# A two-block float32 model on one core: scan products of a chunk issued together, inverse roots spread as a rounded pair, decay sums of the step sizes later

### What does this kernel compute?

```python
def ssd_scan(xs, dt, A, Bm, Cm):            # 8 groups of 4 heads, chunks of 128 tokens
    def step(state, inp):
        x_c, a_c, B_c, C_c = inp
        cum = jnp.cumsum(a_c, axis=1)
        cum_t = jnp.moveaxis(cum, 1, -1)
        seg = cum_t[..., :, None] - cum_t[..., None, :]
        decay = jnp.exp(jnp.where(causal, seg, -jnp.inf))
        cb = jnp.einsum('bign,bjgn->bgij', C_c, B_c)
        y_intra = jnp.einsum('bgij,bghij,bjghp->bighp', cb, decay, x_c)
        y_inter = jnp.einsum('bign,bghpn->bighp', C_c, state) * jnp.exp(cum)[..., None]
        last = cum[:, -1]
        w_end = jnp.exp(last[:, None] - cum)
        new_state = state * jnp.exp(last)[..., None, None] + jnp.einsum(
            'bjgn,bjgh,bjghp->bghpn', B_c, w_end, x_c)
        return new_state, y_intra + y_inter
    ...

def gated_group_rms_norm(y, z, w, groups):  # groups = 8, of 256 channels
    g = y.astype(jnp.float32) * jax.nn.silu(z.astype(jnp.float32))
    gs = g.reshape(*g.shape[:-1], groups, -1)
    gs = gs * lax.rsqrt(jnp.mean(jnp.square(gs), axis=-1, keepdims=True) + EPS)
    return (gs.reshape(g.shape) * w.astype(jnp.float32)).astype(y.dtype)
```

### What was edited?

Three edits. First, in `ssd(g)`, the products of a chunk are issued in one step: at step 10c + 12 the output of chunk c, the new state of chunk c, and then the decay sums, the turned inputs and the exponent rows of chunk c + 1; the steps of ScalarE and VectorE are moved to fit. Second, `y_spread` does two products in the rounded form, on the high part of the inverse roots (rounded by ScalarE) and on the rest (by VectorE), with a rounded copy of the needed identity columns as the stationary operand, where one float32 product stood. Third, the decay sums in `dt_steps` stand at step 19 where they stood at step 16.

```diff
+    nrmh = region(64, *((f"nrmh{i}", [P, T], F32R) for i in range(2)))
+    nrml = region(68, *((f"nrml{i}", [P, T], F32R) for i in range(2)))
+    idr, = region(72, ("idr", [P, 4], F32R))
...
 # TensorE, dt_steps
-                if s == 16:
+                if s == 19:
                     pe.wait_ge(s_modc, 8)
                     pe.wait_ge(s_hb, 8)
                     pe.wait_ge(s_dtv, 5)
...
 # TensorE, ssd(g)
             for s in range(48):
                 for c in range(NC):
-                    if s == 10 * c:
-                        decay_sums(c)
-                    if s == 10 * c + 1:
-                        turned(c)
-                    if s == 10 * c + 2 and c > 0:
-                        exp_rows(c)
-                    if s == 10 * c + 8 and c < NC - 1:
-                        state_new(c)
                     if s == 10 * c + 12:
                         output(c)
+                        if c < NC - 1:
+                            state_new(c)
+                for c in range(NC):
+                    if s == 10 * c + 2:
+                        decay_sums(c)
+                        turned(c)
+                        if c > 0:
+                            exp_rows(c)
                 yield
...
 # TensorE, y_spread
-            pe.matmul(BK[7][:, :], ident[:, 32 * (g % 4):32 * (g % 4) + 1].to_broadcast([P, P]), nrm[g // 4][:, :],
-                      start=True, stop=True).then_inc(s_ysp, 1)
+            if i == 0:
+                pe.wait_ge(s_idr, 1)
+            row = idr[:, g % 4:g % 4 + 1].to_broadcast([P, P])
+            pe.matmul(BK[7][:, :], row, nrmh[g // 4][:, :], start=True, stop=False)
+            pe.matmul(BK[7][:, :], row, nrml[g // 4][:, :], start=False, stop=True).then_inc(s_ysp, 1)
...
 # ScalarE, ssd(g)
-                    if s == 10 * c + 1:
+                    if s == 10 * c + 3:
                         decays(c, 0)
-                    if s == 10 * c + 2:
+                        natural(c)
+                    if s == 10 * c + 4:
                         decays(c, 1)
-                    if s == 10 * c + 3:
-                        natural(c)
...
+        def y_inv_hi(b):
+            act.wait_ge(s_sgq, 8)
+            act.wait_ge(s_yinv, b + 1)
+            act.activation(nrmh[b][:, :], nrm[b][:, :], ACTF.Copy).then_inc(s_yhi, 1)
...
+                if kind == "ga" and m in (2, 4):
+                    y_inv_hi(m // 2 - 1)
...
 # VectorE, ssd(g)
-                    if s == 10 * c + 10 and c < NC - 1:
+                    if s == 10 * c + 13 and c < NC - 1:
                         state_next(c)
...
-            own(e) if i < 3 else e.then_inc(s_yrec, 1)
+            own(e) if i < 3 else e.then_inc(s_yinv, 1)
+
+        def y_inv_lo(b):
+            v.wait_ge(s_yhi, b + 1)
+            v.tensor_tensor(nrml[b][:, :], nrm[b][:, :], nrmh[b][:, :].bitcast(F32),
+                            ALU.subtract).then_inc(s_yrec, 1)
...
+            if q == 8:
+                v.tensor_copy(idr[:, :], ident[:, :].rearrange("p (a b) -> p a b", b=32)[:, :, 0]).then_inc(s_idr, 1)
+            if q in (11, 12):
+                y_inv_lo(q - 11)
```

More of the change, by code:

```diff
@@ L238, in build_program @@
     s_ysq, s_ysum, s_yrt, s_yrec, s_ysp, s_yn = (sem(n) for n in ("s_ysq", "s_ysum", "s_yroot", "s_yrec", "s_yspread", "s_yn"))
+    s_yinv, s_yhi, s_idr = sem("s_yinv"), sem("s_yinv_hi"), sem("s_id_rounded")
     s_vg, s_vt, s_v = sem("s_vg"), sem("s_v_turned"), sem("s_v")
```

### What does the profiler show before the change?

One profiled execution on the slowest core, in us unless ns is written; L12 is line 12 of the kernel. 1 busy time (PEld: TensorE's weight loads), 2 busy tenths in 40 slices (PEclk: granted clock), 3 DMA queues, 4 the chain that ended last, 5 costly groups with the idle time before them and its releaser, 6 DMA issues.

```text
span 1490.1 us, 25626 instructions
## 1 busy us (share of the span) xinstructions
PE 1452.9 (98%) x10224; PEld 1153.0 (77%) x10224; DVE 878.1 (59%) x1220; ACT 619.3 (42%) x962; POOL 196.0 (13%) x233
## 2 busy tenths in 40 slices
PE   5999999999999999999999999999999999999897
PEld 4777777777788877788887888888887777777676
DVE  3587777767545654874646442244444876666736
ACT  4464444544555522332224431133323444453534
POOL 0000000000007788840003200000000000000000
PEclk7999999999999999999999999999999999999999
DMA  9432222222245565543332333333333211111111
GB/s 306 123 85 71 72 71 74 69 80 76 71 114 155 150 176 163 163 118 94 99 100 71 99 99 99 99 88 98 98 100 84 77 53 44 49 54 42 49 43 57
DMA packets 263980, 142.89 MB, mean 96 GB/s; under 512 B 4869, under 2 KB 261946, under 8 KB 263866
## 3 DMA queue, kind: packets, MB, share of 16 engines
q1 hardware_dynamic: 263866, 141.26, 33.3%
HBM read 139.14 MB, written 2.10 MB: 95 GB/s over the span
## 4 chain that ended last, share of the span: by engine, by line
PE 91%; DVE 5%; ACT 1%; issue 1%; DMA 1%; SPq 0%; DVEq 0%; ACTq 0%
PE PS L592 25%; PE PS L594 24%; PE PS L593 23%; PE PS L804 1%; PE PS L1074 1%; PE PS L1090 1%; DVE Hl L1843 1%; PE PS L768 1%; PE PS L809 1%; PE PS L788 1%; PE PS L1082 1%; PE PS L663 1%; PE PS L1030 1%; PE PS L971 1%; PE PS L778 1%
## 5 line engine op out<-in xcount | busy, mean ns | idle before, releaser
L592 PE MATMUL PS<-Hh,whi 128*128 128x512 f32 x1226 | 515.4, 420 | 2.7 <-DVE Hl L1843 2.3
L594 PE MATMUL PS<-Hh,wlo 128*128 128x512 f32 x1226 | 479.6, 391 | 0.0
L593 PE MATMUL PS<-Hl,whi 128*128 128x512 f32 x1226 | 479.1, 391 | 0.0
L1831 DVE TENSOR_TENSOR wlo<-raw,whi 128x1024 fp32r<-128x1024 f32 (+1 forms) x211 | 280.1, 1327 | 112.5 <-ACT whi L1269 111.9
L1269 ACT ACTIVATE whi<-raw 128x1024 fp32r<-128x1024 f32 (+1 forms) x211 | 221.8, 1051 | 149.0 <-PE PS L594 146.2
L592 PEld LDWEIGHTS PS<-Hh,whi 128*128 128x128 f32 x1226 | 230.7, 188 | 65.1 <-issue 19.3
L594 PEld LDWEIGHTS PS<-Hh,wlo 128*128 128x128 f32 x1226 | 230.4, 188 | 49.9
L593 PEld LDWEIGHTS PS<-Hl,whi 128*128 128x128 f32 x1226 | 231.3, 189 | 46.1 <-issue 7.0
L490 POOL TENSOR_TENSOR mbuf<-mbuf,cact 128x1024 f32<-128x1024 f32 x32 | 62.2, 1945 | 448.5 <-DMA mbuf<-in_w_mod_dram 448.5
L592 PE MATMUL PS<-YBh,whi 128*128 128x512 f32 x256 | 99.6, 389 | 0.0
L593 PE MATMUL PS<-YBl,whi 128*128 128x512 f32 x256 | 99.6, 389 | 0.0
(11 more groups left out here) (420 smaller groups left out, 1819.6 us busy)
## 6 DMA issues: line engine op xcount, KB each, us to landing
raw<-in_w_in_dram SPq DMA_DIRECT2D x106, 512.0 KB, 4.0
raw<-in_w_ff_dram SPq DMA_DIRECT2D x64, 512.0 KB, 4.1
mbuf<-in_w_mod_dram SPq DMA_DIRECT2D x32, 512.0 KB, 4.0
wm<-in_w_mod_dram SPq DMA_DIRECT2D x8, 1024.0 KB, 9.8
raw<-in_w_branch_ssm_dram SPq DMA_DIRECT2D x16, 512.0 KB, 4.1
raw<-in_w_out_dram SPq DMA_DIRECT2D x10, 512.0 KB, 4.2
raw<-in_w_branch_gm_dram SPq DMA_DIRECT2D x8, 512.0 KB, 4.2
raw<-in_w_out_dram SPq DMA_DIRECT2D x6, 448.0 KB, 3.8
```

Source lines behind the costliest of these rows:

```text
L592: pe.matmul(bank[:, :], whi[s][:, k, :], xh[:, kk, :], start=kk == 0, stop=False)
L593: pe.matmul(bank[:, :], whi[s][:, k, :], xl[:, kk, :], start=False, stop=False)
L594: last = pe.matmul(bank[:, :], wlo[s][:, k, :], xh[:, kk, :], start=False, stop=t == end - 1 and k == (order or range(kt))[-1])
L1831: v.tensor_tensor(wlo[s][:, 0:kt, :], raw[s][:, 0:kt, :], whi[s][:, 0:kt, :].bitcast(F32), ALU.subtract).then_inc(s_wlo, 1)
```

### What were the times without the change?

| | |
|---|---|
| median of three runs | 1491.4 us (1491.22 to 1493.42) |
| profiled execution | 1491.28 us, span 1490.1 us |
| PE busy | 1452.9 us, 98% of the span |
| DVE busy | 878.1 us, 59% |
| ACT busy | 619.3 us, 42% |
| chain that ended last | PE 91%, DVE 5%, ACT 1%, issue 1%, DMA 1% |
| granted TensorE clock, mean | 0.988 |

### What happened to the run time?

Change in run time: -0.44%.

The changed kernel takes 1486.41 us (median of four runs, 1484.56 to 1487.02); the kernel before took 1492.41 us beside it (1491.22 to 1494.73). The ratio is 0.9956, with a 95% interval of 0.9945 to 0.9968: 6.0 us faster, about 0.4%, and 4.8 to 8.2 us by the interval.

A forecast was written before the change was run, and what follows sets the result against it. The prediction took TensorE, busy 98% of the span, to bound the kernel in all three places. It summed 1.6 + 3.4 + 2 = 7 us, all on the path, to 1484.6 us, range 1481.0 to 1489.0.

The forecast's parts named there:

- 1.6 us for the decay sums: Decay sums' wait for VectorE: issued three channel steps later, they find their operand ready, so the 1.6 us wait goes.
- 3.4 us for the spreads: Eight spreads: two rounded products (0.46 us) replace 0.94 us on PE; exit delay stays, 0.42 us saved each, 3.4 us.
- 2 us for the joined scan: Scan products: same work when joined, but fewer boundaries with the large products; 2 us saved, between 0 and 5.
- the claim that its consequence is hidden: After the moved decay sums: ScalarE gets the sums about 0.4 us later, which should be hidden.
- some 80 returns to the large product: Scan: each return costs about 0.05 to 0.1 us; half counted as saved, since semaphore waits now stand between short products.
- The way to the other side: Joined scan: late inputs delay a weight split or scan operand 0.3 us in 32 chunks, 10 us, 1494.5 us; slower 0.06.

### Why the prediction came out right, and which of its steps did not

The prediction summed three savings on TensorE's path, 1.6 us for the decay sums, 3.4 us for the spreads and 2 us for the joined scan, to 7 us and 1484.6 us (7 us off the 1491.4 us of before would be 1484.4 us). Measured were 1486.41 us, 6.0 us less than the kernel before beside it. The direction held, as did TensorE as the bound and, within 1 us, the sum; two steps were wrong in mechanism. Below, the lead of a kernel over the kernel before is read by pairing the 5040 large products of two traces in order and taking the difference of their starts.

**Main cause: the spreads.** The largest part of the gain is the eight float32 products of 512 columns that became two rounded products each. With that edit alone the kernel took 1490.12 us beside 1493.3 us (ratio 0.998, interval 0.9971 to 0.999), and its lead grows by 0.40 us at each spread, 3.2 us in all, with the edit alone and in the changed kernel alike. The prediction had 0.42 us each, and its reason holds too: behind a float32 product the next one starts late, and that delay stays. A float32 product of one column, the modulation sum, stands ahead of each spread, and with the pair it is the second of the two that starts late, 0.31 us behind the first (530.46 to 530.77), where the large product did before. So the float32 product that was replaced held TensorE for 0.40 us more than two rounded ones at 0.23 us, about 0.86 us, 3.8 times one rounded product. The Trainium skill's page "FP8 and Floating Point Precision", under "TensorE Precision Notes", says that true FP32 takes four passes through the array; the trace comes close to that, with 3.8 times, read from starts alone.

**The decay sums: the local saving was right, the claim that its consequence is hidden was not.** The wait of 1.6 us for VectorE before the decay sums goes, and with the restart of an empty engine 1.84 us are won on the spot. The prediction went on that ScalarE and VectorE, which get the sums 0.4 us later, hide that. With the sums moved alone they do not: the kernel took 1493.52 us, in one execution, beside 1493.3 us, and TensorE lost the whole 1.83 us again between 86.2 and 100.8 us of the trace, mostly in waits of 0.8 us (turned inputs, for VectorE's convolution result) and 0.6 us (new state, for VectorE's weighted inputs). VectorE was the limit of that stretch, and an earlier TensorE only waits for it elsewhere. In the changed kernel the joined scan puts both products later, and so 1.5 us of the move are kept: with the sums put back in the changed kernel (1488.3 us, one execution) TensorE's lead is 1.52 us smaller at the end of the scan. With the new state left at its old step (1488.05 us, one execution, with the float32 product still at the spreads), 0.8 us of waiting for VectorE stand before it and the lead is 0.53 us where the changed kernel has 1.59 us. What the edit is worth is therefore 0 alone and 1.5 us beside the join. These are single traces, and the wait itself varies by some 0.3 us from trace to trace. The prediction's 1.6 us came out nearly right by the join's help, of which it said nothing; that was luck.

**The joined scan: 1.3 us, not 2, and held down by something else.** The prediction counted some 80 returns to the large product at 0.05 us and let semaphore waits between short products eat half of them. With the join alone the kernel took 1489.96 us beside 1493.3 us, and the trace gives the join 1.3 us of that, 0.04 us for each of 32 chunks. But with all waits inside the group taken out, where earlier ones imply them (1485.51 us), the group stays at 2.94 us and the gain of the scan at 1.35 us: waits cost nothing there. What the join saves in a full chunk is small because the joined group is as long as its four parts: output with exponent rows, new state, decay sums and turned inputs. In the trace before, three of the four parts stand here (the fourth, the decay sums, is the 0.51 us that the prediction read from 235.42 to 236.16):

```profile
233.58 0.60 PE L788 MATMUL PS<-xw,xn 128*128 128x256 f32 x2
...
234.25 0.39 PE L593 MATMUL PS<-Hl,whi 128*128 128x512 f32 x1
...
236.62 0.49 PE L768 MATMUL PS<-ident,cf 128*128 128x128 f32 x3
...
237.40 0.39 PE L593 MATMUL PS<-Hl,whi 128*128 128x512 f32 x1
237.63 0.40 PE L594 MATMUL PS<-Hh,wlo 128*128 128x512 f32 x1
...
239.51 0.39 PE L593 MATMUL PS<-Hl,whi 128*128 128x512 f32 x1
```

Each part is counted to the start of the second large product behind it less 0.23 us, and output and exponent rows begin at 237.63 plus 0.23. That gives 0.51 us for the decay sums, 0.55 for the turned inputs, 1.42 for output and exponent rows and 0.44 for the new state, 2.92 us together, against 2.94 us for the joined group. (At 0.227 us for a large product they are 2.96 and 2.94 us, so up to 0.02 us may be saved inside.) The new state's product is a float32 one of 256 columns. It took 0.44 us between large products and takes 0.53 us before the bf16 product in the group. With it left out of the group, the group lasts 2.41 us, and the scan's lead grows by 2.63 us from 100.8 to 429.9 us in place of 1.35 us, shown by one run's trace. Where the 1.3 us come from was added up over the traces from 110 to 429.9 us, with every large product at 0.227 us: about half is in the small groups and their returns (79.8 us before, 79.2 us joined, most of it in the first group of each scan), and about half is in the large products behind each return, which start 0.23 to 0.24 us apart for a few products and then 0.227. Whether the weight load or the change of type makes the bubbles inside the group stays open.

**The way to the other side did not come.** The prediction's strongest case against itself was that ScalarE and VectorE, served in one lump, would make a weight split late by 0.3 us in each chunk, 10 us. They do wait longer (ScalarE's decays wait for the decay sums 65.0 us in all, against 34.3 us before), but TensorE has no wait at all in the changed kernel between 60 and 430 us, which takes in the whole scan, and its lead grows to the end of it.

**The sum.** 3.2 us for the spreads, 1.3 us for the join and 1.5 us for the sums later are 6.0 us, as is the difference of the medians; that one is known only to between 4.8 and 8.2 us, so the closeness is partly chance. The two profiled executions differ by 6.8 us in span, which is another sum: 1.61 us were there before the first edit, and 1.14 us were lost again at 600 us. The second is a dip of the TensorE clock, and the clock also differed ahead of the first edit (both below).

### What carries over to other kernels?

Where TensorE is busy 98% of the span, a small float32 product beside the large ones still costs in full; split its streamed operand into two rounded parts when idle engines can do the rounding. Two products were enough here because the stationary operand holds only ones and zeros and has no rest of its own. Before counting a removed wait as won, follow the next products down the program and ask whether the engine that was late has caught up, and if it has not, move its later consumers with it. Before joining small products, look at each one's boundary: one that costs nothing between large products, as the 0.44 us float32 product of 256 columns here, is better left there. The kernel with everything of this change but the new state in the group was not run.

### What did the runs show of the hardware?

**The clock after one and the same stall.** Behind the gate tiles TensorE waits in every kernel here for VectorE's split of the gated branch, 1.4 us and then 0.8 us. In the trace before, the products behind it ran at full clock. In the changed kernel, whose edits lie ahead of that place, the granted clock fell to half. PE's timeline, before:

```profile
608.53 0.47 PE L592 MATMUL PS<-Hh,whi 128*128 128x512 f32 x1 [1.37 <-DVE Hl L1843]
610.22 0.47 PE L592 MATMUL PS<-Hh,whi 128*128 128x512 f32 x1 [0.76 <-DVE Hl L1843]
612.13 0.39 PE L592 MATMUL PS<-Hh,whi 128*128 128x512 f32 x1
```

and after:

```profile
600.86 0.47 PE L596 MATMUL PS<-Hh,whi 128*128 128x512 f32 x1 [1.37 <-DVE Hl L1856]
602.54 0.65 PE L596 MATMUL PS<-Hh,whi 128*128 128x512 f32 x1 [0.75 <-DVE Hl L1856]
602.99 0.63 PE L597 MATMUL PS<-Hl,whi 128*128 128x512 f32 x1
603.42 0.63 PE L598 MATMUL PS<-Hh,wlo 128*128 128x512 f32 x1
```

Starts are 0.43 us apart there against 0.23 us, and the windows of the changed kernel show the granted clock in the column after POOL's:

```profile
602.00:604.00 2.00, 1.46 (x4) 1.08 (x5) 2.00 (x3) 0.00 (x0) 0.97 (x1) 0.67 0.00 0
604.00:606.00 2.00, 2.00 (x7) 1.54 (x6) 2.00 (x5) 0.63 (x1) 0.00 (x0) 0.50 0.00 0
```

0.50 is 1.2 GHz, and this dip cost 1.14 us. At this stall the clock fell in three of the eight traces; the others are the changed kernel without its inner waits and the one with the new state apart. Whether the change makes the dip more likely is not shown. With the spread alone changed, the profiled execution took 1492.72 us at a mean clock of 0.984, and another of the same kernel 1487.84 us at 0.992; in the trace of the first the clock was at 0.50 from 1140 to 1150 us, and 1.84 us of lead were lost between 1085 and 1165 us. The 19 executions of the kernel before lie between 1490.96 and 1495.99 us. The slowest has the lowest clock, 0.984, but the clock is not all of it: 1490.96 us and 1495.53 us both have 0.988. So the spans of two single profiles can differ here by more than an edit of 2 us, while over the stretches at full clock between 72 and 596 us a lead moved by 0.4 us at most where nothing was changed. The Trainium skill's page "TensorE: Matmul & The Clock Gate", under "What's actually happening", says of the first matmuls of a kernel that the point where the clock rises varies from run to run. The traces agree: the granted clock was 0.76 before and 0.83 after between 10 and 20 us, and 0.56 and 0.66 between 20 and 30 us, where the two kernels have the same program. The lead of 1.61 us ahead of every edit is there by 47 us and does not move from then on; how much of it the clock made was not told apart.

**Waits between short products are free here.** Up to nine waits that were already satisfied stood in one group, mostly of products of 128 columns. Taking them out changed nothing: the group lasts 2.94 us with them and without.
